# Identity products into a free PSUM bank, ahead of TensorE's waits in a two-layer diffusion trunk

## What was changed

A helper `keep_busy` issues a number of fp32 products of the identity with columns of the constants. Their results go to a PSUM bank that nothing reads before it is written anew, and no semaphore is tied to them. It is called at 13 places of a layer's program, each ahead of a wait of TensorE or of a piece of `ada`; of the two calls within the loop over token groups one runs for both groups and one for the second alone. Blank lines of the diff are left out.

```diff
@@ -465,6 +465,14 @@
                     if tiles[-1] == KT - 1:
                         last.then_inc(sem["norm_mm"], 1)
+                def keep_busy(bank_out, times, cols=slice(0, 512)):
+                    for _ in range(times):
+                        mm(ps[:, bank_out, cols], ident, const[:, cols], start=cols.start == 0, stop=True, skip_group_check=True)
                 for i in range(ADA_FIRST):
                     if i >= 2:
                         pe.wait_ge(sem["ada_row"], rise(l, "ada_row", i - 1))
@@ -477,6 +485,7 @@
                         ada_transpose(i - 1, 5)
                 pe.wait_ge(sem["ada_dve"], rise(l, "ada_dve", ADA_FIRST - 1))
                 ada_transpose(ADA_FIRST - 1, 5)
+                keep_busy(7, 2)
                 pe.wait_ge(sem["h_act"], rise(l, "h_act", 1))
                 pe.wait_ge(sem["h_dve"], rise(l, "h_dve", 1))
@@ -525,6 +534,7 @@
                 ada(ADA_FIRST, 7)
                 ada_transpose(ADA_FIRST, 6)
+                keep_busy(5, 3)
                 pe.wait_ge(sem["pad_act"], rise(l, "pad_act", 1))
@@ -552,6 +562,7 @@
                 last.then_inc(sem["ret_kt"], 1)
                 ada(ADA_FIRST + 1, 3)
+                keep_busy(4, 8)
                 pe.wait_ge(sem["nat_p"], rise(l, "nat_p", 1))
                 for b in range(3):
@@ -560,6 +571,7 @@
                                                    nat_s[:, (b * HEADS + h) * P:(b * HEADS + h + 1) * P], ident)
                 last.then_inc(sem["nat_tr"], 1)
                 ada_transpose(ADA_FIRST + 1, 4)
+                keep_busy(3, 1)
                 pe.wait_ge(sem["nat_pt"], rise(l, "nat_pt", 1))
                 for j in range(2):
                     for s in range(NS):
@@ -593,9 +605,11 @@
                 pe.wait_ge(sem["ret_og"], rise(l, "ret_og", 1))
                 mm(bank(2), C("blockones"), ef.rearrange("p h c -> p (h c)"), start=True, stop=True).then_inc(sem["ret_mean"], 1)
+                keep_busy(7, 1)
                 pe.wait_ge(sem["ret_sq"], rise(l, "ret_sq", 1))
                 pe.wait_ge(sem["nat_out"], rise(l, "nat_out", 1))
                 mm(bank(3), C("blockones"), eb.rearrange("p h c -> p (h c)"), start=True, stop=True).then_inc(sem["ret_var"], 1)
+                keep_busy(7, 2)
                 pe.wait_ge(sem["ret_out"], rise(l, "ret_out", 1))
                 pe.wait_ge(sem["ret_st"], rise(l, "ret_st", 1))
@@ -662,6 +676,7 @@
                     if s == 1:
                         pe.wait_ge(sem["qd_exp"], rise(l, "qd_exp", 1))
                     ada(i, 6 + s, range(first, first + count))
+                    keep_busy(6 + s, 2, slice(P, 512))
                     for b in range(LEVELS):
                         for g in range(2):
@@ -681,6 +696,8 @@
                         i, first, count = ada_piece(s, b)
                         if b == 0:
+                            if s == 1:
+                                keep_busy(7, 2, slice(P, 512))
                             ada(i, 6 + s, range(first, first + count))
                             continue
                         if b == 1:
@@ -735,9 +752,10 @@
                                           group(g, 7)[:, 2 * j:2 * j + 2, :].rearrange("p i c -> p (i c)"),
                                           start=True, stop=True)
                         last.then_inc(sem["gs_mm"], 1)
+                keep_busy(0, 1)
                 pe.wait_ge(sem["gn_sq"], rise(l, "gn_sq", 1))
                 mm(bank(7), C("blockones"), group(0, 3).rearrange("p h c -> p (h c)"), start=True, stop=True).then_inc(sem["gn_mm"], 1)
+                keep_busy(0, 2)
                 pe.wait_ge(sem["gn_out"], rise(l, "gn_out", 1))
                 pe.wait_ge(sem["nat_out"], rise(l, "nat_out", 1))
@@ -757,6 +775,7 @@
                         norm_sum(norm2, 1 + i, 5, range(first[i - 1], first[i]))
                 norm_sum(norm2, 1 + OUT_SLOTS, 5, range(first[-2], KT))
+                keep_busy(7, 6)
                 pe.wait_ge(sem["h_act"], rise(l, "h_act", 2))
                 pe.wait_ge(sem["h_dve"], rise(l, "h_dve", 2))
                 rw = Q("router_w").rearrange("p (k n) -> p k n", k=KT)
```

## The program it belongs to

```python
def trunk_layer(x, cond, p, cache):
    ada = jax.nn.silu(cond) @ p['ada_w'] + p['ada_b']
    sh_m, sc_m, g_m, sh_f, sc_f, g_f = jnp.split(ada[:, None, :], 6, axis=-1)
    hm = rms_norm(x, p['norm_mix_w']) * (1.0 + sc_m) + sh_m
    m, st = token_mixer(hm, p, cache)
    x = x + g_m * m
    hf = rms_norm(x, p['norm_ffn_w']) * (1.0 + sc_f) + sh_f
    x = x + g_f * hier_moe(hf, p)
    return x, st

def hier_moe(h, p):
    ...
    combine = jnp.sum(jax.nn.one_hot(eid, N_EXPERTS, dtype=jnp.float32) * (gw * tw)[..., None], axis=1)
    hg = jnp.einsum('nd,edf->nef', x, p['moe_w_gate'])
    hu = jnp.einsum('nd,edf->nef', x, p['moe_w_up'])
    act = jax.nn.silu(hg) * hu * combine.astype(x.dtype)[..., None]
    y = jnp.einsum('nef,efd->nd', act, p['moe_w_down'])
```

## The kernel as it stood

| | |
|---|---|
| median of 3 runs | 1182.69 us (1182.53 to 1182.78) |
| the profiled execution | 1183.86 us, span 1181.9 us |
| mean granted TensorE clock | 0.886 |
| TensorE matmul busy | 902.2 us (76%), 8292 records |
| VectorE, ScalarE, GpSimd busy | 342.4, 214.7, 97.0 us |
| chain that ended last | PE 46%, DMA 33%, DVE 7%, issue 6%, ACT 3%, POOL 2% |
| expert weights in that chain | DMA ring_all<-in_moe 28% |

### Profiler output for the unedited kernel

One profiled execution on the slowest core, in us unless ns is written; L12 is line 12 of the kernel. 1 busy time (PEld: TensorE's weight loads), 2 busy tenths in 40 slices (PEclk: granted clock), 3 DMA queues, 4 the chain that ended last, 5 costly groups with the idle time before them and its releaser, 6 DMA issues.

```text
span 1181.9 us, 19212 instructions
## 1 busy us (share of the span) xinstructions
PE 902.2 (76%) x8292; PEld 657.3 (56%) x8292; DVE 342.4 (29%) x633; ACT 214.7 (18%) x374; POOL 97.0 (8%) x101
## 2 busy tenths in 40 slices
PE   4489968889878767666566898779889677777764
PEld 3369957778765333333253897668778633333331
DVE  0136463645133000000012556445541500000001
ACT  1314451112021000000013244411120300000000
POOL 0000020504001000000000001122220100000000
PEclk8689988998978988888887899789899599888888
DMA  9934470110194999999996346311005589999996
GB/s 392 429 154 175 159 281 6 38 42 3 49 377 171 409 409 409 410 409 409 417 421 290 149 172 258 143 37 42 6 2 198 229 322 409 410 409 409 409 409 246
DMA packets 56660, 298.98 MB, mean 253 GB/s; under 512 B 2432, under 2 KB 2432, under 8 KB 51840
## 3 DMA queue, kind: packets, MB, share of 16 engines
q1 hardware_dynamic: 56160, 296.67, 62.7%
q0 software_dynamic: 416, 1.05, 0.3%
HBM read 295.61 MB, written 2.10 MB: 252 GB/s over the span
## 4 chain that ended last, share of the span: by engine, by line
PE 46%; DMA 33%; DVE 7%; issue 6%; ACT 3%; SPq 2%; POOL 2%; DVEq 0%; POOLq 0%; ACTq 0%
DMA ring_all<-in_moe 28%; PE ps L815 6%; DMA param<-in_param 5%; PE ps L753 5%; PE ps L512 4%; PE ps L513 4%; PE ps L514 4%; PE ps L607 4%; PE ps L488 3%; PE ps L704 2%; PE ps L793 2%; SPq L388 1%; POOL arena L1647 1%; PE ps L765 1%; PE ps L728 1%
## 5 line engine op out<-in xcount | busy, mean ns | idle before, releaser
L815 PE MATMUL ps<-ring_all,arena 128*32 128x512 f32 x1024 | 151.0, 745 | 105.7 <-DMA ring_all<-in_moe 104.1
L815 PEld LDWEIGHTS ps<-ring_all,arena 128*32 128x32 f32 x1024 | 35.7, 135 | 212.4 <-DMA ring_all<-in_moe 121.7
L512 PE MATMUL ps<-arena_r 128*128 128x256 f32 x384 | 110.0, 286 | 10.4 <-DVE ring_r L1228 10.4
L514 PE MATMUL ps<-arena_r,ring_r 128*128 128x256 f32 x384 | 109.1, 284 | 0.0
L513 PE MATMUL ps<-hT_r,arena_r 128*128 128x256 f32 x384 | 108.7, 283 | 0.0
L1556 DVE TENSOR_TENSOR arena<-ps,arena 128x256 f32<-128x256 f32 x16 | 6.8, 425 | 303.9 <-ACT arena L1136 303.9
L512 PEld LDWEIGHTS ps<-arena_r 128*128 128x128 f32 x384 | 73.8, 192 | 10.6 <-DVE ring_r L1228 10.6
L448 PE MATMUL ps<-ring,condp 128*32 128x128 f32 x1536 | 56.9, 298 | 23.4 <-DMA ring<-in_ada_w 15.2
L513 PEld LDWEIGHTS ps<-hT_r,arena_r 128*128 128x128 f32 x384 | 73.7, 192 | 0.0
L514 PEld LDWEIGHTS ps<-arena_r,ring_r 128*128 128x128 f32 x384 | 73.6, 192 | 0.0
L1228 DVE TENSOR_TENSOR ring_r<-ring,arena_r 128x2048 fp32r<-128x2048 f32 x24 | 54.8, 2292 | 56.8 <-ACT arena_r L985 56.6
(11 more groups left out here) (276 smaller groups left out, 1126.5 us busy)
## 6 DMA issues: line engine op xcount, KB each, us to landing
ring_all<-in_moe SPq DMA_DIRECT2D x96, 2048.0 KB, 22.5
ring<-in_ada_w SPq DMA_DIRECT2D x16, 3072.0 KB, 11.3
ring<-in_w_feat SPq DMA_DIRECT2D x8, 3072.0 KB, 24.1
ring<-in_w_tok SPq DMA_DIRECT2D x2, 2112.0 KB, 30.8
ring<-in_w_out SPq DMA_DIRECT2D x2, 2048.0 KB, 7.2
ring<-in_w_out SPq DMA_DIRECT2D x4, 1024.0 KB, 4.8
param<-in_param SPq DMA_DIRECT2D x2, 1501.5 KB, 31.5
const<-in_const SPq DMA_DIRECT2D x1, 1899.0 KB, 15.9
```

What stands on the lines that cost most here:

```text
L512: mm(out, hi, ph_hi[:, k, :], start=k == 0, stop=False)
L514: last = mm(out, low[:, k, tile], ph_hi[:, k, :], start=False, stop=k == KT - 1)
L815: last = mm(ps[rows, 4, :].rearrange("p (w n) -> p w n", w=2), xg[:, q % 2, 4 * i + k, rows], up_gate(i, e, k), start=i + k == 0, stop=i = ...
```

## A guess before measuring

The prediction took the chain of waits between TensorE and VectorE, ScalarE and GpSimd as the bound in mixers and routing. About 14 us a layer, 28 in all, less 10 gave 18 us saved: 1165 us, between 1153 and 1179.

## On the chip

Run time went down by 3.1%.

With the identity products the kernel takes 1146.24 us (median of 4 runs, 1144.68 to 1149.02) against 1182.74 before: a ratio of 0.969, 95% interval 0.967 to 0.971. That is 36.5 us less.

A forecast was written before the change was run, and what follows sets the result against it.

The forecast's parts named there:

- The three groups priced from rows: L572 attention products, L765 router records and L488 first projection: 2.1, about 3.5 and 1.7 us lost to the low clock.
- The other short groups: First scores, attention transposes, ranks and delta rule starts, behind waits: put together at 7 us a layer, an estimate.
- The deduction of 10 us for overruns and a late clock: Taken off the 28 us gain for gaps filled a little too far and for clock that rises late.
- the 28 us: Gain from short groups behind waits in mixers and routing at full clock: about 14 us a layer, two layers.
- The eight products that were priced at 7.4 us: Filler ahead of L559, the attention transposes: eight products, 7.4 us, against a wait of 6.7 us.
- the six ahead of the router: Filler ahead of L765, the router records: six products, 5.6 us, against a wait of 5.7 us.
- the 18 us: Net gain predicted for the whole kernel: 28 us less 10 us.
- The expert stage "keeps its length": Expert stage, bound by its weights: starts earlier by the gain won before it, with unchanged length.
- The way to the other side: Filling begins at low clock, products cost twice, 64 us a layer against waits hardly over 35; near 1200 us; slower 0.09.

## Looking back

### Why the gain was twice the predicted one

**The cause of the outcome: the clock.** The kernel takes 36.5 us less because TensorE's own groups behind the gaps run at the upper clock. The router records went from 7.03 to 3.75 us a layer, the window at the router from a granted clock of 0.65 to 1.00. When each call issued one product of 8 columns instead, at the same places, the kernel took 1183.6 us against 1184.5 before, at a mean clock of 0.884, and the router records took 7.01 us at a clock of 0.50: without the products' busy time nothing is won. With the three calls of the routing left out, the router records went back to 7.0 us and the kernel took 1160.1 us, while the groups of the mixers stayed short. The Trainium skill ("TensorE: Matmul & The Clock Gate", section "What's actually happening") says that "the default state is throttled, and activity releases the throttle". The traces agree: the mean clock is 0.930 with the full products, 0.884 with the thin ones.

**Direction and mechanism: right.** The prediction said that idle gaps lower the clock, that the filler raises it, and that the chain in the mixers and the routing, where DMA hardly enters, passes the gain on. It did.

**The three groups priced from rows: right in sum.** Predicted were 2.1 us a layer for the first attention products, 3.5 for the router and 1.7 for the first projection, together 7.3. Measured in layer 1: 1.87 (4.81 to 2.94), 3.28 and 2.54 (16.54 to 14.00), together 7.7. Right behind the first projection 0.4 of that went again (3.49 to 3.93 us).

**The other short groups: the larger of the two terms that failed.** The prediction put all other groups behind waits together at 7 us a layer, without a row for any: the first scores, the attention transposes, the ranks and the starts of the delta rule. In layer 1 they won 12.6. The four kinds it named won 8.8: the first scores 1.7 (4.55 to 2.84 with both their lines), the transposes 1.5 (2.84 to 1.32), the ranks 1.1 (2.36 to 1.30), the delta rule's start 2.6 and its second long product group 1.9 (5.57 to 3.67). Groups it did not name won the rest: the output projection's start 1.7 (22.67 to 20.99), the first gather of tokens 1.55 (5.37 to 3.82) and two small groups 0.6. Over two layers that is about 11 us more than was put down.

**The deduction of 10 us for overruns and a late clock: the other term that failed.** From the 28 us that it added up, the prediction took off 10 for filler that outlasts its gap and for a clock that rises late, with no row behind it. What the traces show of overrun is 0.4 us ahead of the attention transposes (from the end of the context scores to them 11.76 us after, 11.35 before) and 0.3 us behind the ranks (2.07 against 1.75), so 0.7 us a layer, 1.5 in all. The eight products that were priced at 7.4 us took 7.07, and the six ahead of the router ended 0.54 us before their wait did. A clock that still falls cost 1.6 us in layer 1 (the inverse's first product group, 3.77 to 5.39 us) and the 0.4 us behind the first projection. So some 4 us went where 10 were taken off.

Both terms erred to the same side, and the 18 us became 36.5, below the range's end at 1153 us. Either of them alone would have left the time at the edge of the range or within it (1153.5 us with the small groups at 12.6, about 1159 with 4 us off). For layer 1 the sum closes: 7.7 and 12.6 won, 0.7, 1.6 and 0.4 lost, and 1.3 from the expert stage give 18.9 us; the two traces differ there by 18.8.

**The expert stage "keeps its length": nearly.** It became 1.2 and 1.3 us shorter in the two layers.

**The way to the other side did not come up, but its price is real.** It was that the fillers would start at the low clock, cost double and outlast their gaps, ending near 1200 us. In the two long gaps they began at the upper clock (7.07 us for 16 records is 0.44 a record). Only the call ahead of the first projection started low, its two products taking 3.76 us in layer 1, and it ended within its wait. Yet with every call doubled the time was 1186.9 us, level with the kernel before (1184.5 beside it), although the mean clock stayed at 0.931. With every call halved, rounded up, it was 1163.7 us: with 3.0 us of a long gap left idle, the group behind it ran at half speed again.

### What to carry to other kernels

Where TensorE waits for other engines inside a chain of small products, look for the same shape at two durations a factor of two apart, and at the window's granted clock: the difference, summed over every group behind a gap, is what filler can win. List all such groups row by row; the small ones together won more here than the large ones. Size each filler to its gap from the trace: half as much gave back nearly half of the gain, and twice as much all of it.

### What the runs showed that was not expected

The clock can also fall behind a gap that was filled. The first inverse steps of a token group (L621's first product to L733) took 27.04 us in both layers of the kernel before (there L607 to L716) and of the one with thin products; with the change as made 27.04 and 28.66 (layers 0 and 1), without the three calls of the routing 28.59 and 30.13, with half the products 30.04 and 30.14, with twice as many 30.08 and 30.16. Where it took longer, the L721 group in it took 5.09 to 6.20 us instead of 3.77. Ahead of it stand two idle times of TensorE, 1.22 and 1.03 us in the kernel after; before, the first of them was missing: the products in front of it ran at the lower clock (3.44 us for L678's group in layer 0, 2.44 for the same group, L693, after) and took that time up. But layer 0 after has both and no fall (27.04 us), so the gaps alone do not decide it; what does was not tried. It cost 1.6 us in the change as made and up to 3.1 us a layer in the other kernels.
